# An output projection's row split moved into an earlier tile, and its last six columns' low parts made by two engines in turn

## The chip, the cores and the metric

The kernel runs on one core of a Trainium2 chip. Its engines work side by side, each on its own list of instructions: TensorE (PE; matrix products), VectorE (DVE), ScalarE (ACT), GpSimd (POOL) and SyncE (SP), which here only issues transfers. They wait for each other through semaphores. The metric is the device time of one execution in microseconds (us).

## What is computed

One inference step of a one-layer encoder for 512 prompt tokens and 64 sample tokens, 576 in all:

```
proj = rmsnorm(x) @ w_in
o_r  = rwkv7_mixer(proj[:, :R_PROJ])        # per head a scan over tokens
o_m  = mamba2_mixer(proj[:, R_PROJ:])       # chunked SSD
h    = x + concat([o_r, o_m]) @ w_out       # the output projection
h    = h + peer_ffn(rmsnorm(h))             # top-16 of 128 x 128 experts per head
y    = rmsnorm(h)
```

The change lies in the mixers' last part and in the product with w_out; both are float32.

## The kernel before

**A float32 product** is made as three products of rounded parts: each operand is copied to a rounded high part (ScalarE), and the low part is what is left over (a subtraction on VectorE or GpSimd). `three_products` (L121) multiplies high by high, high by low and low by high.

**The mixer** (`mix`, L739) takes the tokens in five tiles, four of 128 and one of 64 (LAST). `tile_parts` (L640) writes out one order of parts for all engines: A1 to A5 prepare a tile, B1 turns its rows, L1 to L6 double a triangular inverse level by level (L1 to L5 in the last tile), B5 solves and updates the state, C1 to C4 norm and scale the output. The A parts of the next tile and the C parts of the tile before stand between the levels. Products go to eight PSUM banks in turn (`Banks`, L702): a job may start when the job eight places ahead of it has been taken out of its bank, by ScalarE or VectorE as `mixer_jobs` (L668) says.

**The output projection** has eight columns c of 128 output rows, each a sum over eight row tiles dt of `om`, the mixers' output, which stands in the later residual `res_x`.

- Its first half (tokens 0 to 287) is done inside the mixer, between the parts of the last tile, in 16 pieces. Piece p is half of the sum of column p // 2: 12 products (`out_piece`, L869; `out_pieces`, L661, says which part takes which piece). VectorE adds each piece to x, which SP loads over `om` (`out_add`, L882; `out_loads`, L950). The rows' high parts are eight copies on ScalarE in B1 of the last tile (L1317); their low parts are eight subtractions on VectorE in L1 (L1582). A column's weights come through two raw buffers and four places for high and low parts; the places are memory of the mixer whose last reader `out_split_high` (L851) waits for, as column 2 for the product `yd` at the end of level 2.
- Its second half (tokens 288 to 575) is `project_out` (L1662), after the block of the mixer ends and all engines have met. All eight columns are loaded and split again: high parts on ScalarE, the low parts of columns 0 and 1 on VectorE, of 2 to 7 on GpSimd. Meanwhile ScalarE squares the first half's sums and VectorE adds the squares up (`AddNorm`, L319); TensorE sums them over partitions (`pe_sums`), ScalarE takes the root, VectorE inverts it and scales (`dve_invert`, `dve_scale`), and ScalarE and VectorE split the normed rows for the routing's products. The second half's squares are summed the same way after its last column; the first score products of the routing (L1882) follow.

After that the kernel routes (`route`), spreads the gates and runs the experts, all bound to TensorE's order.

## Time and profile before

| | us |
|---|---|
| median of three runs | 2471.6 (2470.35 to 2476.43) |
| the profiled execution: time | 2467.47 |
| its span | 2465.7 |
| TensorE busy in the span | 2377.1 (96%) |
| VectorE, ScalarE, GpSimd busy | 1575.9, 958.1, 615.3 |
| last tile of the mixer after B1's start | 446.3 to 517.2 |
| second half of the projection, to the second sum of squares | 517.2 to 558.5 |
| first score products of the routing | 573.8 |

Busy shares are averages over very different stages. The mixer is a weave of short steps on four engines, while all after 573.8 us is a row of products on TensorE. What a change in a stage is worth is read from the pauses of that stage and from what ended them.

### The profile page before, as it was taken

What the parts mean: (1) busy time and instruction counts of PE and PEld (TensorE: products, weight loads), DVE (VectorE), ACT (ScalarE), POOL (GpSimd) and SP (SyncE); (2) the same over time, 40 slices, a digit from 0 to 9 for tenths busy, and PEclk for the clock granted to TensorE, in tenths of its full rate; (3) what the DMA queues carried; (4) which work ended last, traced back from release to release, by engine and by line L of the source; (5) the groups of instructions that cost most, each with busy time, mean ns of one, the idle gap of its engine ahead of it and who ended that gap; (6) DMA issues with size and microseconds to landing.
All of it is one profiled execution on the core that took longest, in us unless ns stands there. A gap on an engine that the chain in (4) does not pass through costs nothing.

```text
span 2465.7 us, 50425 instructions
## 1 busy us (share of the span) xinstructions
PE 2377.1 (96%) x20030; PEld 2326.6 (94%) x20030; DVE 1575.9 (64%) x2908; ACT 958.1 (39%) x1858; POOL 615.3 (25%) x302
## 2 busy tenths in 40 slices
PE   8997888889999999999999999999999999999998
PEld 7996777888999999999999999999999999999998
DVE  5545666567798959999454445444554455777776
ACT  4335554343333338999422222222222222222222
POOL 2434444233555551111311222112221120000000
PEclk9998999799999999999999999999999999999999
DMA  4441111242333334767623332323323323545451
GB/s 174 139 131 41 28 28 32 71 160 66 107 106 107 106 108 156 226 205 243 238 97 104 113 109 102 104 96 112 123 88 103 112 99 100 173 167 188 169 169 68
DMA packets 166351, 300.24 MB, mean 122 GB/s; under 512 B 12176, under 2 KB 103632, under 8 KB 162008
## 3 DMA queue, kind: packets, MB, share of 16 engines
q1 hardware_dynamic: 166232, 298.57, 36.4%
q8 instruction: 85, 1.39, 0.2%
q14 instruction: 34, 0.28, 0.0%
HBM read 234.23 MB, written 64.31 MB: 121 GB/s over the span
## 4 chain that ended last, share of the span: by engine, by line
PE 74%; DVE 2%; issue 1%; POOL 0%; ACT 0%; DMA 0%; SPq 0%; DVEq 0%; ACTq 0%; POOLq 0%
PE banks L123 23%; PE banks L125 23%; PE banks L124 23%; PE banks L2179 5%; PE banks L1882 1%; POOL u_low L2058 0%; DVE n_sq L340 0%; DVE n_y L300 0%; DVE gates_in L2568 0%; DMA u_raw<-arg_w_out 0%; DMA q_raw<-arg_w_q 0%; DVE res_lo L307 0%; DVE n_inv L293 0%; DVE gelu_out L2564 0%; DVE onehot_pairs L2267 0%
## 5 line engine op out<-in xcount | busy, mean ns | idle before, releaser
L123 PE MATMUL banks<-w_high,v_high 128*128 128x288 f32 x2048 | 604.0, 295 | 0.4
L125 PE MATMUL banks<-w_high,v_low 128*128 128x288 f32 x2048 | 604.3, 295 | 0.0
L124 PE MATMUL banks<-w_low,v_high 128*128 128x288 f32 x2048 | 602.9, 294 | 0.0
L123 PE MATMUL banks<-res_hi,u_high 128*128 128x288 f32 x1456 | 441.8, 303 | 10.0 <-DVE u_low L1698 7.1
L124 PE MATMUL banks<-res_lo,u_high 128*128 128x288 f32 x1456 | 429.9, 295 | 0.0
L125 PE MATMUL banks<-res_hi,u_low 128*128 128x288 f32 x1456 | 429.8, 295 | 0.0
L123 PEld LDWEIGHTS banks<-w_high,v_high 128*128 128x128 f32 x2048 | 384.1, 188 | 3.7 <-DVE w_low L2481 3.7
L125 PEld LDWEIGHTS banks<-w_high,v_low 128*128 128x128 f32 x2048 | 384.2, 188 | 0.0
L124 PEld LDWEIGHTS banks<-w_low,v_high 128*128 128x128 f32 x2048 | 384.1, 188 | 0.1
L2505 DVE TENSOR_TENSOR res_x<-banks,res_x 128x288 f32<-128x288 f32 x496 | 218.0, 454 | 250.3 <-PE banks L125 250.3
L2058 POOL TENSOR_TENSOR u_low<-u_raw,u_high 128x1024 fp32r<-128x1024 f32 x71 | 181.4, 2555 | 684.5 <-ACT u_high L2054 684.5
L2392 ACT ACTIVATE v_high<-v_raw 128x1024 fp32r<-128x1024 f32 x128 | 135.3, 1059 | 459.4 <-PE banks L125 459.4
L2476 DVE TENSOR_TENSOR gated<-gelu_out,gates_in 128x576 f32<-128x576 f32 x128 | 156.9, 1225 | 212.6 <-ACT gelu_out L2449 189.1
L123 PEld LDWEIGHTS banks<-res_hi,u_high 128*128 128x128 f32 x1456 | 274.7, 189 | 10.5 <-DVE u_low L1698 7.3
L124 PEld LDWEIGHTS banks<-res_lo,u_high 128*128 128x128 f32 x1456 | 274.7, 189 | 0.0
L125 PEld LDWEIGHTS banks<-res_hi,u_low 128*128 128x128 f32 x1456 | 274.0, 188 | 0.0
L123 PE MATMUL banks<-res_hi,q_wh 128*128 128x288 f32 x864 | 257.4, 298 | 0.4
L125 PE MATMUL banks<-res_hi,q_wl 128*128 128x288 f32 x864 | 254.9, 295 | 0.0
L124 PE MATMUL banks<-res_lo,q_wh 128*128 128x288 f32 x864 | 254.8, 295 | 0.0
L2481 DVE TENSOR_TENSOR w_low<-gated,w_high 128x576 fp32r<-128x576 f32 x128 | 189.0, 1477 | 54.6 <-ACT w_high L2441 54.6
L2267 DVE TENSOR_TENSOR onehot_pairs<-numbers,cur_keys 128x896 f32<-128x896 f32 x144 | 195.4, 1357 | 14.5 <-PE banks L2179 13.7
L2396 DVE TENSOR_TENSOR v_low<-v_raw,v_high 128x1024 fp32r<-128x1024 f32 x128 | 156.6, 1225 | 43.5 <-ACT v_high L2392 43.5
(391 smaller groups left out, 4213.8 us busy)
## 6 DMA issues: line engine op xcount, KB each, us to landing
v_raw<-arg_v SPq DMA_DIRECT2D x128, 512.0 KB, 3.8
scratch_gates<-gate_stage SPq DMA_DIRECT2D x18, 2048.0 KB, 7.8
gates_in<-scratch_gates SPq DMA_DIRECT2D x32, 1152.0 KB, 7.0
u_raw<-arg_u SPq DMA_DIRECT2D x35, 1024.0 KB, 5.6
q_raw<-arg_u SPq DMA_DIRECT2D x38, 512.0 KB, 3.6
scratch_hidden<-gelu_ahead SPq DMA_DIRECT2D x56, 288.0 KB, 2.3
gelu_out<-scratch_hidden SPq DMA_DIRECT2D x56, 288.0 KB, 2.9
in_raw<-arg_w_in SPq DMA_DIRECT2D x25, 512.0 KB, 4.6
```

The source lines that it names most:

```text
L123: pe.matmul(out, ah, bh, start=first, stop=False)
L124: pe.matmul(out, ah, bl, start=False, stop=False)
L125: return pe.matmul(out, al, bh, start=False, stop=last)
L1882: ins = pe.matmul(bank[0:T, (n % 4) * P:(n % 4 + 1) * P], qT[:, c % 2, tok:tok + T], keys[:, c % 2, :], start=True, stop=True)
L2058: pool.tensor_tensor(self.lo[:, jj % 2], self.raw[:, jj // 2, jj % 2], self.hi[:, jj % 2].bitcast(F32), ALU.subtract).then_inc(self.low, 1)
L2179: ins = pe.matmul(core.psum[:, g % BANKS, t * P:(t + 1) * P], pair[:, g % SLOTS, t, :], pair[:, g % SLOTS, FOUR + t, :], start=True, stop= ...
L2267: dve.tensor_tensor(pair[:, g % SLOTS, 0:n, :], bc(iota[:, :], 1, [P, n, N_KEYS]), bc(cur[:, g].rearrange("p a t -> p (a t)")[:, 0:n], 2, ...
L2392: act.activation(vh[:, q], v_raw[:, q], ACT.Copy).then_inc(v_high, 1)
L2396: dve.tensor_tensor(vl[:, q], v_raw[:, q], vh[:, q].bitcast(F32), ALU.subtract).then_inc(v_low, 1)
L2476: dve.tensor_tensor(prod[:, jj % 2, :], gelu[:, jj % 2, :], gates[:, par, :, jj], ALU.mult).then_inc(prod_done, 1)
L2481: dve.tensor_tensor(wl[:, par, jj, :], prod[:, jj % 2, :], wh[:, par, jj, :].bitcast(F32), ALU.subtract).then_inc(w_low, 1)
L2505: dve.tensor_tensor(x, core.psum[:, 4 + k % 4, 0:HALF], x, ALU.add).then_inc(out_added, 1)
```

## The change

- The rows' split moves from the last tile to B5 of the fourth: ScalarE copies between taking om and taking u, VectorE subtracts before it takes the state; column 0's high and low part go with it. Column 1's are made in B1 and L1.
- The pieces move: 0 behind B5's last product of the fourth tile, 1 behind B1 of the last, 2 and 3 in L2, 4 in L3, 5 in L4, 6 in C4 as before, 7 and 8 in L5, 9 and 10 in B5, 11 to 15 in C1.
- At the end of the mixer's loads SP also loads raw columns 0 to 2 for the second half, to where `u.raw` will lie, once piece 9 and the eighth low part are done.
- The second half begins with columns 6 and 7, whose high and low parts stay in place from the mixer, and takes columns and rows in the order 6, 7, 0 to 5. Only columns 0 to 5 are split again. Their low parts are made strictly in turn (each waits for the one before): 0, 2 and 4 on VectorE, 1, 3 and 5 on GpSimd. Column 4's stands on VectorE ahead of its fourth residual add.
- The first half's sum of squares moves behind the third column.

The diff, without context lines and without the passing of `raw_ahead` and of the row order to `AddNorm`:

```diff
@@ -350,6 @@ ahead of MixParams
+
+
+OUT_ORDER = (DT - 2, DT - 1, *range(DT - 2))
@@ -660,9 @@ out_pieces
 def out_pieces(part, i):
...
-if i == NT - 1:
-    return {"L2": (0, 1), "L3": (2, 3), "L4": (4, 5), "L5": (7, 8), "B5": (9,), "C1": tuple(range(10, 16))}.get(part, ())
-return (6,) if (part, i) == ("C4", NT - 2) else ()
+return {NT - 2: {"B5": (0,), "C4": (6,)},
+        NT - 1: {"B1": (1,), "L2": (2, 3), "L3": (4,), "L4": (5,), "L5": (7, 8), "B5": (9, 10),
+                 "C1": (11, 12, 13, 14, 15)}}.get(i, {}).get(part, ())
@@ -687,7 @@ mixer_jobs
-        one[3:3] = pieces
+        if i == NT - 1:
+            one[3:3] = pieces[1:]
+            one[1:1] = pieces[:1]
+        else:
+            one += pieces
+    elif part == "B1":
+        one += pieces
@@ -844,6 @@ mix
+    core.wout_kept = [(w_hi[n], w_lo[n]) for n in (2, 3)]
+    core.wout_raw_ahead = raw_ahead
@@ -959,6 @@ mix, SP: end of out_loads
+                sp.wait_ge(core.wout_low, DT)
+                job_done(sp, "wo9", LAST)
+                for c in range(3):
+                    sp.dma_start(raw_ahead[:, c + 1], a["w_out"][c]).then_inc(core.wout_loaded[c], 16)
@@ -1105,6 @@ mix, PE: end of b1
+                for p in out_pieces("B1", i):
+                    out_piece(pe, p)
@@ -1207,6 @@ mix, PE: b5, after y
+                if i == LAST:
+                    out_piece(pe, out_pieces("B5", i)[0])
@@ -1224,8 @@ mix, PE: b5, after u
-                for p in out_pieces("B5", i):
-                    out_piece(pe, p)
+                if i == LAST:
+                    out_piece(pe, out_pieces("B5", i)[1])
@@ -1233,6 @@ mix, PE: end of b5
+                if i == LAST - 1:
+                    out_piece(pe, out_pieces("B5", i)[0])
@@ -1310,12 @@ mix, ACT: end of b1
-                    a_over(act, LAST)
-                    b.wait_taken(act, "or", 2)
-                    b.wait_taken(act, "om", 2)
-                    for dt in range(DT):
-                        act.activation(o_hi[:, dt], om[:, dt, 0:HALF], ACT.Copy).then_inc(core.o_high, 1)
-                    out_split_high(act, 0)
+                    out_split_high(act, 1)
@@ -1340,7 @@ mix, ACT: level
             def level(n):
                 def run(i, tok, T, rc, xc):
...
-                        for c in {2: (1,), 3: (2,), 4: (3, 4), 5: (5, 6)}.get(n, ()):
+                        for c in {3: (2,), 4: (3, 4), 5: (5, 6)}.get(n, ()):
@@ -1359,6 @@ mix, ACT: b5, after om
+                if i == LAST - 1:
+                    a_over(act, LAST)
+                    b.wait_taken(act, "or", 2)
+                    b.wait_taken(act, "om", 2)
+                    for dt in range(DT):
+                        act.activation(o_hi[:, dt], om[:, dt, 0:HALF], ACT.Copy).then_inc(core.o_high, 1)
+                    out_split_high(act, 0)
@@ -1548,6 @@ mix, DVE: b1, after s0d
+                for p in out_pieces("B5", i - 1)[0:1] if i == LAST else ():
+                    out_add(dve, p)
@@ -1559,6 @@ mix, DVE: end of b1
+                for p in out_pieces("B1", i):
+                    out_add(dve, p)
@@ -1575,14 @@ mix, DVE: level
                 def run(i, tok, T, rc, xc):
...
-                    if i == LAST and n == 1:
-                        b.wait_taken(dve, "mz", LAST)
-                        for dt in range(DT):
-                            dve.wait_ge(core.o_high, dt + 1)
-                            dve.tensor_tensor(o_lo[:, dt], om[:, dt, 0:HALF], o_hi[:, dt].bitcast(F32),
-                                              ALU.subtract).then_inc(core.o_low, 1)
...
-                        for c in {1: (0,), 2: (1,), 3: (2,), 4: (3, 4), 5: (5, 6)}[n]:
+                        for c in {1: (1,), 3: (2,), 4: (3, 4), 5: (5, 6)}.get(n, ()):
@@ -1619,8 @@ mix, DVE: b5
             def b5(i, tok, T, rc, xc):
...
-                for p in out_pieces("B5", i):
-                    out_add(dve, p)
+                    for p in out_pieces("B5", i):
+                        out_add(dve, p)
+                if i == LAST - 1:
+                    b.wait_taken(dve, "mz", LAST)
+                    for dt in range(DT):
+                        dve.wait_ge(core.o_high, dt + 1)
+                        dve.tensor_tensor(o_lo[:, dt], om[:, dt, 0:HALF], o_hi[:, dt].bitcast(F32),
+                                          ALU.subtract).then_inc(core.o_low, 1)
+                    out_split_low(dve, 0)
@@ -1664,21 @@ project_out
-    KEPT = DT - 2
-    more_h = core.sb("wout_wh", [P, KEPT, DT * P], F32R, ctx=ctx)
-    more_l = core.sb("wout_wl", [P, KEPT, DT * P], F32R, ctx=ctx)
+    AGAIN = DT - 2
+    more_h = core.sb("wout_wh", [P, AGAIN - 2, DT * P], F32R, ctx=ctx)
+    more_l = core.sb("wout_wl", [P, AGAIN - 2, DT * P], F32R, ctx=ctx)
...
     def raw(c):
-        return u.raw[:, c % 4 // 2, c % 2]
+        place = (c + 1) % 4
+        if c < 3:
+            return core.wout_raw_ahead[:, place]
+        return u.raw[:, place // 2, place % 2]
...
     def wh(c):
+        if c >= AGAIN:
+            return core.wout_kept[c - AGAIN][0]
...
     def wl(c):
+        if c >= AGAIN:
+            return core.wout_kept[c - AGAIN][1]
@@ -1695,89 @@ project_out
     def split_low(eng, c):
...
+        eng.wait_ge(w_low, DT + c)
...
     def sp_out(sp):
-        for c in range(4):
-            load(sp, c)
+        load(sp, 3)
...
+            pair = slice(OUT_ORDER[2 * n], OUT_ORDER[2 * n] + 2)
...
-            sp.dma_start(acts.x[:, 2 * n:2 * n + 2, cols], a["x"][:, 2 * n:2 * n + 2, cols]).then_inc(core.x_in[n], 16)
-        for c in range(4, DT):
+            sp.dma_start(acts.x[:, pair, cols], a["x"][:, pair, cols]).then_inc(core.x_in[OUT_ORDER[2 * n] // 2], 16)
+        for c in range(4, AGAIN):
...
-        sp.wait_ge(w_low, 2 * DT)
+        sp.wait_ge(w_low, DT + AGAIN)
...
     def pool_out(pool):
-        pool.wait_ge(w_low, DT + 2)
-        for c in range(2, DT):
+        for c in range(1, AGAIN, 2):
...
     def pe_out(pe):
-        for c in range(DT):
-            pe.wait_ge(w_low, DT + c + 1)
-            if c >= 4:
-                pe.wait_ge(added, c - 3)
-            for dt in range(DT):
-                if c == 0:
-                    pe.wait_ge(low, DT + dt + 1)
+        for k, c in enumerate(OUT_ORDER):
+            if c < AGAIN:
+                pe.wait_ge(w_low, DT + c + 1)
+            if k >= 4:
+                pe.wait_ge(added, k - 3)
+            for n, dt in enumerate(OUT_ORDER):
+                if k == 0:
+                    pe.wait_ge(low, DT + n + 1)
...
-                ins = three_products(pe, bank(c), wh(c)[:, w], wl(c)[:, w], acts.hi[:, dt, cols],
-                                     acts.lo[:, dt, cols], dt == 0, dt == DT - 1)
+                ins = three_products(pe, bank(k), wh(c)[:, w], wl(c)[:, w], acts.hi[:, dt, cols],
+                                     acts.lo[:, dt, cols], n == 0, n == DT - 1)
...
-            if c == 1:
+            if k == 2:
...
     def act_out(act):
-        for dt in range(DT):
-            if dt == 6:
-                split_high(act, 0)
+        for dt in OUT_ORDER:
...
-        split_high(act, 1)
-        split_high(act, 2)
+        for c in range(3):
+            split_high(act, c)
...
-        for c in range(3, DT):
+        for c in range(3, AGAIN):
...
-        for c in range(DT):
-            act.wait_ge(added, c + 1)
-            norm.act_square(act, 1, c)
-            if c == 1:
+        for k in range(DT):
+            act.wait_ge(added, k + 1)
+            norm.act_square(act, 1, k)
+            if k == 2:
...
-            if c == 2:
...
-            if 3 <= c < 7:
-                for dt in range(2 * c - 6, 2 * c - 4):
+            if 3 <= k < 7:
+                for dt in range(2 * k - 6, 2 * k - 4):
...
     def dve_out(dve):
-        for dt in range(DT):
-            if dt == 6:
-                split_low(dve, 0)
-            dve.wait_ge(high, DT + dt + 1)
+        for n, dt in enumerate(OUT_ORDER):
+            dve.wait_ge(high, DT + n + 1)
...
-        split_low(dve, 1)
+        split_low(dve, 0)
+        split_low(dve, 2)
...
-        for c in range(DT):
+        for k, c in enumerate(OUT_ORDER):
+            if k == 3:
+                split_low(dve, 4)
...
-            dve.wait_ge(done, c + 1)
-            dve.tensor_tensor(x, bank(c), x, ALU.add).then_inc(added, 1)
-            if c >= 2:
-                norm.dve_add(dve, 1, c - 1)
-            if c == 2:
+            dve.wait_ge(done, k + 1)
+            dve.tensor_tensor(x, bank(k), x, ALU.add).then_inc(added, 1)
+            if k >= 2:
+                norm.dve_add(dve, 1, k - 1)
+            if k == 2:
...
-            if 3 <= c < 7:
-                for dt in range(2 * c - 6, 2 * c - 4):
+            if 3 <= k < 7:
+                for dt in range(2 * k - 6, 2 * k - 4):
...
-                for dt in range(2 * c - 6, 2 * c - 4):
+                for dt in range(2 * k - 6, 2 * k - 4):
```

## Rows read from the trace of the kernel before

**Rows 1.** The page's head.

```profile
span 2465.7 us, 50425 instructions
```

**Rows 2.** Windows: stretch, length; busy us (instructions) by engine; clock, DMA.

```profile
428.30:435.90 7.60, 7.60 (x42) 7.53 (x43) 5.00 (x5) 1.88 (x4) 3.82 (x3) 0.56 0.00 0
...
443.00:459.40 16.40, 12.28 (x129) 11.35 (x130) 10.89 (x24) 7.26 (x17) 0.00 (x0) 0.50 0.13 37
...
466.39:469.37 2.98, 2.98 (x15) 2.70 (x13) 0.00 (x0) 2.08 (x3) 0.00 (x0) 0.55 0.52 181
...
472.16:473.94 1.78, 1.78 (x14) 1.62 (x12) 1.78 (x4) 0.00 (x0) 1.70 (x2) 1.00 0.00 0
...
573.80:2450.00 1876.20, 1871.86 (x14261) 1862.78 (x14260) 1228.09 (x2315) 702.38 (x1335) 404.04 (x158) 1.00 0.40 132
```

**Rows 3.** Timeline, TensorE: start, us, instruction, [idle before, what ended it].

```profile
446.30 1.09 PE L1092 MATMUL banks<-ident,a_r_hat 64*128 64x64 f32 x8 [1.57 <-DVE state_tmp L1628]
...
452.14 1.11 PE L1082 MATMUL banks<-mT_inv_blocks 64*64 64x64 f32 x8 [1.89 <-DVE mT_inv_blocks L1561]
...
464.39 0.68 PE L1082 MATMUL banks<-level,mT_inv_blocks 64*64 64x64 f32 x8 [1.62 <-DVE level L1475]
...
498.43 0.46 PE L1241 MATMUL banks<-ident,y_mamba 64*128 64x64 f32 x4 [2.13 <-POOL y_mamba L1437]
...
523.00 0.61 PE L123 MATMUL banks<-res_hi,u_high 128*128 128x288 f32 x1 [7.14 <-DVE u_low L1698]
...
558.55 1.07 PE L345 MATMUL banks<-n_sq,ones 128*128 128x288 f32 x2 [4.87 <-DVE n_sq L340]
```

**Rows 4.** Timeline, ScalarE and VectorE: fourth tile's wait, the o rows' split.

```profile
440.67 0.60 ACT L1265 ACTIVATE u_sol<-banks 128x512 f32<-128x512 f32 x1 [5.15 <-PE banks L1191]
...
448.55 2.76 ACT L1317 ACTIVATE wout_o_hi<-res_x 128x288 fp32r<-128x288 f32 x8
...
444.77 0.86 DVE L1628 TENSOR_TENSOR state_tmp<-banks,s_mid_pairs 64x256 f32<-64x256 f32 x2 [11.43 <-PE banks L1197]
...
455.35 3.02 DVE L1582 TENSOR_TENSOR wout_o_lo<-res_x,wout_o_hi 128x288 fp32r<-128x288 f32 x8
```

**Rows 5.** Timeline, TensorE and VectorE: level 3, the mixer's last adds.

```profile
471.14 1.09 PE L1082 MATMUL banks<-mT_inv_blocks 64*64 64x64 f32 x16
...
472.80 1.21 DVE L867 TENSOR_TENSOR wout_hi_lo_c<-pm_in,wout_hi_lo_c 128x1024 fp32r<-128x1024 f32 x1
...
514.30 2.67 DVE L890 TENSOR_TENSOR res_x<-banks,res_x 128x288 f32<-128x288 f32 x6
```

**Rows 6.** Second half: timeline by engine, two chain rows, one load row (median landing).

```profile
517.27 2.11 ACT L1739 ACTIVATE res_hi<-res_x 128x288 fp32r<-128x288 f32 x6 [0.99 <-PEq L938]
...
530.22 3.88 ACT L1694 ACTIVATE wout_wh<-u_raw 128x1024 fp32r<-128x1024 f32 x4
...
537.57 1.06 ACT L1694 ACTIVATE wout_wh<-u_raw 128x1024 fp32r<-128x1024 f32 x1 [3.47 <-DMA u_raw<-arg_w_out]
...
538.82 1.06 ACT L214 ACTIVATE q_wh<-q_raw 128x1024 fp32r<-128x1024 f32 x1 [0.18 <-DMA q_raw<-arg_w_q]
...
541.04 1.94 DVE L293 RECIPROCAL n_inv<-n_root 128x288 f32<-128x288 f32 x1
...
543.39 2.65 DVE L340 TENSOR_TENSOR n_sq<-n_sq 128x288 f32<-128x288 f32 x1
...
524.90 2.36 POOL L1698 TENSOR_TENSOR wout_wl<-u_raw,wout_wh 128x1024 fp32r<-128x1024 f32 x1 [25.52 <-DVE u_low L1698]
...
543.35 4.96 POOL L218 TENSOR_TENSOR q_wl<-q_raw,q_wh 128x1024 fp32r<-128x1024 f32 x2
...
525.30 2.29 DVE n_sq L340
...
527.68 0.47 DVE n_sq L340
...
u_raw<-arg_w_out SPq DMA_DIRECT2D x8, 512.0 KB, 5.4
```

More of the change, by code:

```diff
@@ L324, in __init__ @@
         self.added = core.norm_sems[2]
+        self.rows = [tuple(range(DT)), OUT_ORDER]
     def slot(self, half, dt):
@@ L333, in act_square @@
             act.wait_ge(self.summed, self.b16 + 1)
-        act.activation(self.slot(half, dt), self.x(half, dt), ACT.Square).then_inc(self.squared, 1)
+        act.activation(self.slot(half, dt), self.x(half, self.rows[half][dt]), ACT.Square).then_inc(self.squared, 1)
     def dve_add(self, dve, half, dt):
@@ L736, in wait_taken, with mix @@
         eng.wait_ge(*self.order[self.number[name, i]])
-def mix(core, params, rows_of_tile, om):
+def mix(core, params, rows_of_tile, om, raw_ahead):
     nc, a = core.nc, core.a
@@ L2681, in build @@
         x = core.sb("res_x", [P, DT, TOK])
+        with ExitStack() as place:
+            core.sb("below_raw", [P, 2, DT, TOK], ctx=place)
+            raw_ahead = core.sb("wout_raw_ahead", [P, 4, DT * P], ctx=place)
         with ExitStack() as both:
@@ L2685, in build @@
             project_in(core, params, rows_of_tile)
-            mix(core, params, rows_of_tile, x)
+            mix(core, params, rows_of_tile, x, raw_ahead)
         acts = Acts(core, ctx, "res", x)
```

## The prediction

> **What bounds the kernel now.** I read the share of busy time first, then windows by stage. From 573.8 us to 2450 us TensorE is busy for 1871.9 of 1876.2 us at full clock, and the diff touches no line that runs there [rows 1, 2]. Whatever TensorE gains or loses before 573.8 us therefore shifts the end one for one, as all engines restart there from TensorE's score products. So the question is only: when do the first scores of the routing start (573.8 us)? Two stretches lie ahead of it. In the mixer's last tile (444.7 to 517.2 us) TensorE is mostly busy, with four pauses, and at half clock in two places [rows 2, 3]. In the second half of the output projection (517.2 to 558.5 us) TensorE waits 7.1 us at its start and 4.9 us at its end; the chain of waits there runs over ScalarE and VectorE, not over TensorE [rows 3, 6].
>
> **The first half, step by step.**
>
> *Splitting the o rows earlier.* ScalarE's eight copies (2.76 us) and the first column's high part (1.06 us, as the q tile's in [rows 6]) go into the fourth tile's wait for u. ScalarE idles 5.15 us there and VectorE 11.4 us, against 3.8 us and 3.02 + 1.21 us of work [rows 4, 5]. What they read is finished (VectorE's last work before its wait is the fifth tile's A5). I cost the move at nothing; without that cover it would cost 3.8 us. On SP the four x loads and the third column's load go out some 19 us earlier, into an idle queue, with nothing behind them that is due sooner.
>
> *Piece 0 before and piece 1 after B1's matmuls.* TensorE pauses there for 1.57 and 1.89 us [rows 3]. A piece takes 1.78 us at full clock and 2.98 us where the clock was mostly half [rows 2]. The granted clock stands at 0.50 from 443 us, the lower of its two levels (1.2 GHz; 1.00 is 2.4 GHz). With piece 0 TensorE has no break after the wait for u, so I take the clock to rise around 447.5 us: at most 1.3 us of delay at piece 0, given back by the transposes behind it, which then run at full rate. VectorE's masks start where they started; sum 0. Bounds: 0.5 us of gain, 1.4 us of loss. The two residual adds on VectorE wait for these pieces and hold the masks queued behind them for 0.4 us, but the next mask waits for TensorE's second block anyway.
>
> *What leaves VectorE in level 1.* Before, the eight low parts and column 0's low part stand there from 455.35 us on, 4.2 us in all, ahead of the group norm, the masks of S1 and those of level 2, and TensorE then waits 1.62 us for level 2 [rows 3, 4]. After, only column 1's low part (1.2 us) stands there: 3.0 us less, and 0.2 us more since the first level's matmuls run at full rate. Level 2's second product starts **3.2 us earlier**, at 461.2 us. TensorE has piece 2 in between and still waits 0.5 us.
>
> *The slow piece.* Before, the piece after that product took 2.98 us, now 1.78 us: **1.2 us**.
>
> *Levels 3 to 5.* The old kernel had seven pieces here (2 to 8), the new one five (4 to 8): 2 x 1.78 = 3.6 us less. But level 3 gets a **new wait**: its piece now belongs to column 2, whose low part VectorE makes in that same level. In the trace that low part ends at 474.01 us (472.80 + 1.21), while TensorE has finished the level's first products at 472.2 us [rows 5]; the high part can't come sooner, since it waits for yd's matmuls, whose operand it overwrites. TensorE waits 1.9 us, and queued behind the piece are the level's second product, st and S3. Net **1.6 us**. Level 4 keeps no wait: column 3's low part and GpSimd's scaling both end before TensorE comes to piece 6, by my line-up of the same durations.
>
> *B5 and the end.* Piece 9 fills the 2.13 us wait for GpSimd's y_mamba [rows 3], piece 10 takes the place that piece 9 had: nothing. After B5 the end is set by VectorE's norm chain and the adds behind it, six in 2.67 us [rows 5]; one add fewer: **0.4 us**. The three loads for the second half go out behind piece 9, some 18 us before the mixer ends, and SP's state stores behind them still come in time.
>
> *The clock.* In the old last tile the slow piece came some 2 us after the 1.62 us pause of level 2. The new 1.9 us wait in level 3 looks like that one, though the 2.13 us pause before y_mamba was followed by no fall that a row shows. I count one more fall in the forecast, priced by the slow piece and what followed it: **-1.5 us**. First half: 3.2 + 1.2 + 1.6 + 0.4 - 1.5 = **4.9 us** (6.4 without the fall).
>
> Here a page speaks against the step at piece 0. The trace shows that from 428.3 to 435.9 us TensorE was busy without a break at mostly half clock [rows 2], the longest such stretch; transposes stand in it. The Trainium skill, "TensorE: Matmul & The Clock Gate", Part 4, PE-mode transpose, says that transposes don't count as busy work for the clock gate in the same way. By that rule B1's transposes behind piece 0 would hold the clock down further than I assume, and the first half would give 3.3 us; by the rows' other rises it gives 4.9. That is the first rival.
>
> **The second half**, counted from the barrier (517.2 us before). TensorE's first two columns need no split now, so it starts about 1 us after the barrier (one copy on ScalarE, one low tile on VectorE) instead of 5.8 us. That is not the gain: TensorE ends its columns early and waits for the last column's squares as before (4.87 us [rows 3]). The gain goes by the chain to those squares.
>
> ScalarE's first copy began at the barrier [rows 6]. It copies eight tiles (2.76 us as in [rows 4]) to 2.85, then makes three high parts to 5.85. VectorE has its eight low tiles at 3.6, column 0 at 5.1. GpSimd takes 2.36 us for column 1 [rows 6]: 7.5. VectorE **waits for it** by the new turn order and ends column 2 at 8.75; queued behind on VectorE are the adds of squares. The first add ends at 9.2, where before it was held up behind GpSimd until 527.59 (10.4 after the barrier). From there to ScalarE's next high part were 2.7 us [rows 6], so 11.9. Then three high parts (0.97 each), and from the q tile's split to VectorE's inverse were 2.22 us (538.82 to 541.04), plus one square 0.38: the inverse starts at 17.4, against 23.84 before. The 3.5 us wait for column 7's load is gone: column 5's load goes out at 7.5, the q tile's 0.4 behind it, and at 5.4 us each [rows 6] they land by 13.4, 0.8 to 1.4 us before ScalarE wants them.
>
> From the inverse to the sum of squares on TensorE were 17.5 us (541.04 to 558.55). Two things come into it: column 4's low part on VectorE (1.2 us), and column 5's on GpSimd right behind it. An add of two SBUF tiles took 2.65 us while GpSimd made a low part, 0.47 us without [rows 6], so one more operation of VectorE is held up, 2.1 us. The sum of squares comes at 17.4 + 17.5 + 3.3 = 38.2 instead of 41.35: **3.2 us**. Bounds: 5.3 if GpSimd holds nothing up, 0 if ScalarE waits for loads as before. TensorE is done with its columns by 30, so it isn't the bound.
>
> **Sum.** 4.9 + 3.2 = 8.1 us. The profiled execution took 2467.47 us (span 2465.7), which gives 2459.4; the runs shown have a median of 2471.6 us, 4.1 above it, and the forecast for a median is 2463.5 us.
>
> **Rivals.**
> - *Half clock through level 1.* If the clock comes back only at 459 us as before, TensorE is late for level 2 and that step gives 1.6 instead of 3.2: 6.5 us, 2465.1. For it: B1's transposes, and two short pauses that remain at the masks. Against: no break longer than 1.1 us is left there.
> - *No further fall.* 9.6 us, 2462.0. For it: the 2.13 us pause that cost nothing. Beside it, GpSimd's last column clear of VectorE's adds: 2 us more, 2460.
> - *The second half gives nothing.* Column 5 and the q tile land late (each load waits for the turn before it), ScalarE's row up to the inverse slips by 3.2 us and the gain is hidden: 4.9 us, 2466.7. For it: three q loads share the queue with column 5. Against: they are issued 9 us sooner after the barrier than before.
> - *Slower.* The clock stays at half from level 3 on, since its long fillers are fewer there now and level 3 gets a pause. A piece then costs 1.2 us on 1.78, and the small products the like: some 6 us more for every 10 us of work. It decides from 13.5 us of work on (8.1 us lost), and for the 30 us from level 3 to the end of B5 it would be 18 - 8 = 10 us slower, 2481. Against: every long busy stretch of the trace brought the clock back, and behind the pause in level 3 TensorE has work without a break to the end of level 5.
>
> **Chances.** Forecast 0.35; no fall or clear adds 0.25; half clock through level 1 0.20; second half nothing 0.13; slower 0.05; anything else 0.02. A measurement of this kernel tells about 0.3%, 7.4 us, from no change. Over that lie the second case and most of the first: faster 0.52, within 0.42, slower 0.06. The range reaches from the clear adds, with 1.5 us for the spread of medians, to the case without the second half, with 3 us: 2458.5 to 2470.
>
> **What would show it.** Right: ScalarE's copies in its wait at 435.5 us; level 2's second product near 461 us; a TensorE wait of 1.9 us on VectorE's column 2 in level 3; ScalarE's first copy of the second half near 512 us; the inverse 17 to 18 us after it; three VectorE operations of over 2 us beside GpSimd. Wrong: TensorE pauses before piece 6 or piece 8, the clock at half over more than one piece, ScalarE waiting for a load, or a first score product less than 5 us earlier than 573.8 us.

## Result and profile after

| | before | after |
|---|---|---|
| median | 2470.35 us (2469.22 to 2476.43) | 2459.05 us (2454.61 to 2460.76) |
| the profiled execution, its span | 2467.47, 2465.7 us | 2454.61, 2452.8 us |
| TensorE busy in the span | 2377.1 us | 2370.3 us |

The ratio is 0.9938 (95% interval 0.9921 to 0.9956): of the 2471.6 us shown before, that is 2456.3 us, 15 us less. The two medians of the table, of five runs each, lie 11.3 us apart. Forecast were 2463.5 us, 8.1 us less, in a range from 2458.5. Direction right, size too small, range too narrow on the low side. Repeated beside other kernels, the changed kernel had ratios of 0.9944, 0.9940, 0.9979 and 0.9950, each known to about 0.002. Over the 30 and 41 executions of the two kernels' own runs the mean is 2459.5 us after and 2471.2 us before, **11.7 us**, known to about 2 us (with the executions of the kernel before that stood beside other kernels, 136 in all, it is 12.3). The first ratio was thus high in gain by luck, but the forecast is still short by some 3.6 us.

The mixer's last tile first: TensorE's pauses in the timeline after, in the columns of [rows 3].

```profile
446.37 0.68 PE L1089 MATMUL banks<-b_hatT,a_hatT 64*64 64x64 f32 x16 [0.35 <-ACT b_hatT L1287]
449.60 0.68 PE L1098 MATMUL banks<-mT_inv_blocks 64*64 64x64 f32 x8 [0.29 <-DVE mT_inv_blocks L1587]
451.32 0.67 PE L1098 MATMUL banks<-mT_inv_blocks 64*64 64x64 f32 x8 [1.05 <-DVE mT_inv_blocks L1587]
458.46 0.68 PE L1098 MATMUL banks<-level,mT_inv_blocks 64*64 64x64 f32 x8 [0.75 <-DVE level L1499]
466.62 0.40 PE L123 MATMUL banks<-wout_o_hi,wout_hi_lo_c 128*128 128x288 f32 x1 [1.83 <-DVE wout_hi_lo_c L879]
489.20 0.46 PE L1263 MATMUL banks<-ident,y_mamba 64*128 64x64 f32 x4 [0.31 <-POOL y_mamba L1461]
```

The pauses of 1.57 and 1.89 us [rows 3] have become 0.35 and 0.29 (piece 0 and piece 1 fill them), the one for y_mamba fell from 2.13 to 0.31, and the new one in level 3 is there, on column 2's low part. The clock of the same stretches (windows on TensorE: stretch, length, busy us with instructions, granted clock, DMA share, GB/s):

```profile
441.40:444.40 3.00, 3.00 (x21) 0.50 0.33 135
444.40:458.50 14.10, 11.64 (x160) 1.00 0.12 38
466.60:475.00 8.40, 8.38 (x108) 1.00 0.18 64
```

Before, the clock stood at half from 443 to 459.4 us [rows 2]; after, it is back when piece 0 ends, and no fall follows in this trace. Now the second half, the timelines of VectorE, GpSimd and TensorE from the barrier on (ScalarE's first copy is at 507.54):

```profile
511.30 1.23 DVE L1735 TENSOR_TENSOR u_low<-wout_raw_ahead,u_high 128x1024 fp32r<-128x1024 f32 x1 [0.24 <-ACT u_high L1730]
515.17 1.23 DVE L1735 TENSOR_TENSOR wout_wl<-wout_raw_ahead,wout_wh 128x1024 fp32r<-128x1024 f32 x1 [2.65 <-POOL u_low L1735]
524.71 1.95 DVE L293 RECIPROCAL n_inv<-n_root 128x288 f32<-128x288 f32 x1 [0.26 <-ACT n_root L352]
528.20 2.57 DVE L341 TENSOR_TENSOR n_sq<-n_sq 128x288 f32<-128x288 f32 x1
530.70 5.21 DVE L300 SCALAR_TENSOR_TENSOR n_y<-res_x,norms,n_inv 128x288 f32<-128x288 f32 x2
544.84 0.45 DVE L341 TENSOR_TENSOR n_sq<-n_sq 128x288 f32<-128x288 f32 x1
...
528.06 2.40 POOL L1735 TENSOR_TENSOR wout_wl<-u_raw,wout_wh 128x1024 fp32r<-128x1024 f32 x1 [5.14 <-DVE wout_wl L1735]
530.42 5.17 POOL L218 TENSOR_TENSOR q_wl<-q_raw,q_wh 128x1024 fp32r<-128x1024 f32 x2
...
545.35 1.33 PE L346 MATMUL banks<-n_sq,ones 128*128 128x288 f32 x2 [5.19 <-DVE n_sq L341]
```

The inverse starts 17.17 us after the barrier (forecast 17.4) and the second sum of squares at 545.35, 37.81 us after it (forecast 38.2, before 41.28). VectorE waits for its turn as said, and three of its operations are held up beside GpSimd: one add of squares and two scalings, which take 2.6 us each where the same ones take 0.45 and 0.47 later.

Every step of the forecast but the further fall of the clock can thus be seen in this one trace. So why the difference in time? The changed stretches cost different amounts in different executions of the same kernel, and one pair of traces does not tell that. The table holds all traces of the study. The marks are starts in the timeline: TensorE's last level of the fourth tile (invT x level), VectorE taking the fourth tile's s product, ScalarE's first copy of the second half, TensorE's first score products. No instruction of TensorE differs ahead of the s product.

| mixer, second half | last level to s product | s product to second half | second half to scores |
|---|---|---|---|
| old, old (before) | 16.5, 13.0, 16.2, 12.9, 13.0 | 72.5, 73.8, 76.3, 73.9, 76.3 | 56.5, 57.1, 57.5, 57.9, 57.2 |
| old, new | 13.1 | 76.2 | 53.3 |
| new, old | 16.3 | 69.8 | 57.6 |
| new, new (after) | 12.8, 12.7, 13.0, 12.5, 16.2 | 65.6, 65.7, 69.9, 70.8, 69.9 | 53.3 in each |
| pieces as before, new | 13.1 | 68.8 | 53.3 |
| no wait in level 3, new | 12.8, 13.0 | 63.3, 66.1 | 53.6, 53.3 |
| new, all low parts on VectorE | 16.2 | 69.8 | 45.4 |
| both of these | 12.8, 13.0 | 63.3, 66.2 | 45.4 in each |

The first figure of a cell in the rows before and after is the pair of traces seen so far. The kernel before was at its best there: 72.5 is the shortest of six traces with the old mixer (mean 74.8), 56.5 the shortest of six with the old second half (mean 57.3). After, 65.6 is the shortest of seven with the new mixer as it is (mean 68.8).

### The profile page after: what moved, and what is told of

The parts are those of the page before. It is cut to its first block, busy times and chain, and to the rows that moved or that the text cites. A ratio compares the mean times of both kernels' runs of the same rounds, so it can differ in the third digit from the quotient of the medians.

```text
span 2452.8 us, 50424 instructions
## 1 busy us (share of the span) xinstructions
PE 2370.3 (97%) x20030; PEld 2319.0 (95%) x20030; DVE 1576.0 (64%) x2909; ACT 955.2 (39%) x1856; POOL 607.8 (25%) x299
## 4 chain that ended last, share of the span: by engine, by line
PE 75%; DVE 2%; issue 1%; ACT 1%; POOL 1%; DVEq 0%; ACTq 0%; POOLq 0%
PE banks L123 23%; PE banks L125 23%; PE banks L124 23%; PE banks L2214 5%; PE banks L1917 1%; POOL u_low L2093 0%; DVE n_y L300 0%; DVE n_sq L341 0%; DVE gates_in L2603 0%; DVE res_lo L307 0%; DVE n_inv L293 0%; DVE gelu_out L2599 0%; DVE onehot_pairs L2302 0%; ACT res_hi L1774 0%; POOL u_low L1735 0%
## 5 line engine op out<-in xcount | busy, mean ns | idle before, releaser
L2302 DVE TENSOR_TENSOR onehot_pairs<-numbers,cur_keys 128x896 f32<-128x896 f32 x144 | 195.4, 1357 | 14.6 <-PE banks L2214 13.7
```

Source lines behind the costliest of these rows:

```text
L2302: dve.tensor_tensor(pair[:, g % SLOTS, 0:n, :], bc(iota[:, :], 1, [P, n, N_KEYS]), bc(cur[:, g].rearrange("p a t -> p (a t)")[:, 0:n], 2, ...
```

## The experiments

### Each half of the change alone, and both kernels again

First half alone: the whole function `project_out` as before, and in the new mixer and the norm, against after:

```diff
-        self.rows = [tuple(range(DT)), OUT_ORDER]
+        self.rows = [tuple(range(DT)), tuple(range(DT))]
...
-                    sp.wait_ge(core.wout_low, DT)
-                    job_done(sp, "wo9", LAST)
-                    for c in range(3):
-                        sp.dma_start(raw_ahead[:, c + 1], a["w_out"][c]).then_inc(core.wout_loaded[c], 16)
```

> The new mixer with the old project_out (eight columns loaded and split again, no early loads). If the steps of the prediction add up and the clock of the fourth tile differs between executions by chance: 4.9 us faster than before with one more fall of the clock, 6.4 to 6.9 us without, so a ratio of 0.998 to 0.997. If the full clock of the fourth tile (428 to 436 us) comes from the change itself: it shows full clock there again, and 8.4 to 9.7 us (ratio 0.9965 to 0.996). In both, the second half takes about 41.4 us from the barrier to the second sum of squares, as before.

Measured: 2464.87 us, ratio 0.9970 (0.9957 to 0.9983), 7.4 us less. The second half took 42.1 us to the second sum of squares.

Second half alone: the whole function `project_out` as after, with the new order of rows in the norm, and in the old mixer, against before:

```diff
+                    sp.wait_ge(core.wout_low, DT)
+                    job_done(sp, "wo9", LAST)
+                    for c in range(3):
+                        sp.dma_start(raw_ahead[:, c + 1], a["w_out"][c]).then_inc(core.wout_loaded[c], 16)
```

> The old mixer (plus the three early loads) with the new project_out. By the prediction's chain: 3.2 us faster than before, by the trace of the changed kernel 3.5 (37.85 us from the barrier to the second sum of squares against 41.35): ratio 0.9986. By the rival that the second half gives nothing: ratio 1.000 and 41 us. The mixer's last tile should look as before: level 2's second product after a pause of 1.6 us, the piece behind it slow. If the fourth tile's half clock at 428 to 436 us is the rule for the old mixer, it stands here too; if it is chance, it can be gone.

Measured: 2466.80 us, ratio 0.9984 (0.9969 to 0.9998), 4.0 us less, with 37.79 us to the second sum of squares. The rival by which the second half gives nothing falls. The two halves add up to 11.4 us, near the 11.7 us of the whole.

The two kernels unchanged:

> The changed kernel, profiled once more. If the clock in the fourth tile differs by chance, TensorE's s product of that tile ends between 441.9 us (full clock, as in the trace of the changed kernel) and 444.7 us (half clock, as before), and level 1 to level 5 keep their steps relative to it: level 2's second product 16.6 us behind it, a wait of 1.8 us in level 3. If the clock follows from the change, it ends at 441.9 us again. Ratio to before 0.9938 as measured, or 0.995 if the first measurement was lucky by the clock.

> The kernel before, profiled once more. If the clock's falls are fixed by the work: half clock from 428 to 436 us, from 443 to 459 us and at 466 to 469 us again, s product of the fourth tile at 444.7 us. If they differ by chance: another place or length, the product up to 2.8 us earlier, and a total that differs by as much. Ratio 1.000 within 0.2%.

Measured: 2457.13 us (ratio 0.9944) and 2470.96 us (0.9997). Before now had full clock ahead of its s product (13.0 us instead of 16.5), so the half clock of [rows 2] from 428 to 436 us, which came 3.5 us dearer, is no property of the code. The changed kernel repeated its 65.7 us.

### Pieces 0 and 1 back in level 2

```diff
-    return {NT - 2: {"B5": (0,), "C4": (6,)},
-            NT - 1: {"B1": (1,), "L2": (2, 3), "L3": (4,), "L4": (5,), "L5": (7, 8), "B5": (9, 10),
+    return {NT - 2: {"C4": (6,)},
+            NT - 1: {"L2": (0, 1), "L3": (2, 3), "L4": (4, 5), "L5": (7, 8), "B5": (9, 10),
...
-                if i == LAST - 1:
-                    out_piece(pe, out_pieces("B5", i)[0])
```

> The changed kernel with the pieces where they were before (0 and 1 in level 2, 2 and 3 in level 3, 4 and 5 in level 4), but with the rows' split still in the fourth tile. Theory: the two pieces around B1 are what brings the clock back at 445 us instead of 459 us. Then it stands at half from the u wait to the end of level 1 as in both traces of before, level 1 gains only by VectorE's relief, and the stretch from the s product to the barrier takes 69 to 71 us (before 72.5 and 73.8, changed kernel 65.6 and 65.7). Rival: VectorE's row split, with the pauses that it made, held the clock down; then full clock from 446 to 460 us here too, and 64 to 66 us, since level 3's new wait is gone as well.

Measured: 68.8 us from the s product to the barrier; 2464.06 us, ratio 0.9966 (0.9951 to 0.9981). TensorE's timeline and its windows:

```profile
442.07 1.08 PE L1108 MATMUL banks<-ident,a_r_hat 64*128 64x64 f32 x8 [1.57 <-DVE state_tmp L1655]
447.91 1.11 PE L1098 MATMUL banks<-mT_inv_blocks 64*64 64x64 f32 x8 [1.89 <-DVE mT_inv_blocks L1585]
...
440.54:446.50 5.96, 3.91 (x48) 0.50 0.07 27
446.50:454.50 8.00, 5.98 (x52) 0.50 0.15 49
454.50:466.00 11.50, 11.50 (x147) 0.93 0.04 15
438.90:456.00 17.10, 12.98 (x140) 0.50 0.20 65
```

The old pauses of 1.57 and 1.89 us are back, and with them the half clock from the s product to the end of level 1, though VectorE's row split is gone from there. Thus it is the two pieces that keep the clock up or bring it back, not the lighter VectorE. In all six traces with the old mixer the clock stood at half there for 17 us; in all eleven with pieces 0 and 1 at B1 it was at full 2.8 us behind the s product (in one of them, the fourth of after, it fell once more, from 9.9 to 13.3 us behind it). Against the trace before, 72.5 - 68.8 = 3.7 us are gained all the same, but that isn't VectorE's relief alone: the wait for y_mamba is filled here as in the changed kernel, and the trace before has half clock in its slow piece, which no other trace with the old mixer has.

### Level 3 without its wait

```diff
-            NT - 1: {"B1": (1,), "L2": (2, 3), "L3": (4,), "L4": (5,),
+            NT - 1: {"B1": (1,), "L2": (2,), "L3": (3,), "L4": (4, 5),
```

> The changed kernel with piece 3 moved from level 2 to level 3 and piece 4 from level 3 to level 4, so that level 3 no longer waits for column 2's low part. If the 1.83 us wait of the trace stands on the path: 1.8 us less from the fourth tile's s product to the barrier (63.8 against 65.6 us at full clock), ratio to before 0.9935 where the changed kernel has 0.9944. Rival: level 3's work only comes earlier and the time is waited for again at y_mamba (0.31 us of wait there becomes 2.1): no gain. Second rival: without the long filler in level 2 the clock falls there: 1 to 3 us worse.

Measured: 63.3 us to the barrier, 2.3 less than after's shortest; 2455.68 us, ratio 0.9945 (0.9926 to 0.9964), which the times alone can't tell from the changed kernel. In level 3, piece 3 runs at once after the first products, and y_mamba is not waited for longer:

```profile
460.58 1.09 PE L1098 MATMUL banks<-mT_inv_blocks 64*64 64x64 f32 x16
461.60 0.40 PE L123 MATMUL banks<-wout_o_hi,wout_hi_b 128*128 128x288 f32 x1
...
485.75 0.46 PE L1263 MATMUL banks<-ident,y_mamba 64*128 64x64 f32 x4 [0.26 <-POOL y_mamba L1461]
```

The wait stood on the path. Whether the clock falls behind it was the next question:

> One more look at the changed kernel. If the fall of the clock behind level 3's wait of 1.83 us depends on what the clock did in the fourth tile (half there: fall; full there: no fall, as in the four traces so far that have this wait), the stretch from the fourth tile's s product to the barrier is 69.8 us where that product ends 16.2 us after the fourth tile's last level (invT x level) begins, and 65.6 us where it ends 12.7 us after. If the two falls are independent, the pairs mix.

> The same once more: 65.6 us from the s product to the barrier without a fall, 69.8 us with one behind level 3's wait.

> One more look at the kernel before: half clock from the u wait to the end of level 1 (443 to 459 us in the first trace) again, 72.5 to 76.2 us from the s product to the barrier, 41.3 to 41.6 us from there to the second sum of squares. If the old pieces let the clock come back in level 1 now and then, it stands at full speed there and the stretch is under 70 us.

> One more look at the kernel without level 3's wait: if that wait is what the clock falls behind, no fall between 466 and 485 us here whatever the fourth tile did, and 63.3 us from the s product to the barrier. If the fall comes from elsewhere: about 67.5 us in some execution.

Measured: the changed kernel fell both times, to 69.9 and 70.8 us, with a full clock in the fourth tile from 15 to 8 us ahead of the s product: the fall doesn't need half clock there. The kernel without the wait took 66.1 us here, with a shorter fall that begins ahead of level 3, 19 us behind the s product (half clock from 469.4 to 476.1 us). Of the four traces without the wait two have this fall, 6.8 us long; with the wait five of seven fall, 24 to 26 us behind the s product and for 10 to 14 us. So a wait of 1.83 us is not needed for a fall, and the fall behind it is longer; whether it is likelier, these counts don't tell. Medians: 2459.85, 2460.52, 2473.71 and 2458.28 us; ratios 0.9940, 0.9979, 1.0002 and 0.9940. The pause and the windows behind it, in the fourth trace of after, and the fall without the wait (last row):

```profile
464.93 0.61 PE L123 MATMUL banks<-wout_o_hi,wout_hi_lo_c 128*128 128x288 f32 x1 [1.83 <-DVE wout_hi_lo_c L879]
...
456.00:464.90 8.90, 7.09 (x99) 0.96 0.01 3
464.90:477.70 12.80, 12.78 (x91) 0.50 0.13 42
477.70:493.00 15.30, 15.29 (x159) 0.99 0.33 104
...
469.40:476.10 6.70, 6.70 (x55) 0.50 0.13 29
```

The kernel before has such a place too, the wait for y_mamba. In its profiled execution no fall came behind it (first row, from the wait's end [rows 3] to the barrier). In its third trace (timeline, then windows) one did, and a shorter one in its second (last two rows):

```profile
498.40:517.20 18.80, 17.43 (x180) 1.00 0.09 29
...
499.47 0.46 PE L1241 MATMUL banks<-ident,y_mamba 64*128 64x64 f32 x4 [2.13 <-POOL y_mamba L1437]
...
500.00:507.00 7.00, 7.00 (x62) 0.54 0.01 2
507.00:513.00 6.00, 6.00 (x46) 0.50 0.00 0
...
500.45 0.46 PE L1241 MATMUL banks<-ident,y_mamba 64*128 64x64 f32 x4 [1.91 <-POOL y_mamba L1437]
...
501.80:508.60 6.80, 6.80 (x59) 0.50 0.01 2
```

Of six traces with the old mixer, five fell there, all but the first: two for 6.8 us and three for 13.7. From the product behind that wait to the barrier they take 21.9 us twice and 24.2 three times, the first 18.8, and all twelve with a changed mixer, where that wait is short and no fall comes behind it, 18.3. Of seven with level 3's wait, five fell there (70.0 us against 65.65).

These falls do not look drawn anew at each pause. In ten traces with a changed mixer the clock also falls for 3.4 us around the fourth tile's s product, behind the 0.69 us wait for u. Where that fall began 0.7 to 0.9 us ahead of the s product (four traces), none followed in levels 2 and 3; where it began 1.4 us ahead (six traces), one always did. Why its moment differs between executions, no run shows.

### All low parts of the second half on VectorE

```diff
-            for c in range(1, AGAIN, 2):
-                split_low(pool, c)
-            for c in range(2):
-                following.split_low(pool, c)
             pool.wait_ge(done, DT)
+            pool.wait_ge(following.low, 2)
...
-            split_low(dve, 0)
-            split_low(dve, 2)
+            for c in range(3):
+                split_low(dve, c)
...
-                if k == 3:
-                    split_low(dve, 4)
+                if k == 2:
+                    split_low(dve, 3)
+                if k == 3:
+                    following.split_low(dve, 0)
```

In the same loop column 4's follows behind the third residual add, column 5's ahead of the inverse, and the second q column's behind the loop.

> The changed kernel with all six columns' low parts and the two q columns' on VectorE, none on GpSimd, no wait for a turn; the second q column's stands behind the last residual add. Theory of the prediction: each of three GpSimd low parts holds up one VectorE operation for 2.1 us (2.57 and twice 2.6 us in the trace against 0.45 to 0.52), and the turn costs 2.65 - 1.2 us. Against that VectorE has 0.5 us more ahead of its inverse; from the barrier to the second sum of squares 37.8 - 6.3 - 1.4 + 0.5 = 30.6 us, where TensorE's own columns end at 29.4: 5.5 to 7.2 us less, ratio to before 0.992 to 0.9915 where the changed kernel has 0.9944. Rival: the held-up operations only wait for something that comes no sooner (ScalarE's squares, TensorE's columns): 1.4 us or less.

Measured: 30.99 us to the second sum of squares and 45.4 to the scores, 6.8 and 7.9 us less than after; 2455.37 us, ratio 0.9931 (0.9910 to 0.9953), in a trace whose mixer fell in level 3. The mean of its six executions is 4.8 us under that of the changed kernel, less than the stretch gives; so few executions don't tell whether some of it is lost elsewhere. VectorE's and TensorE's timelines:

```profile
522.58 1.23 DVE L1735 TENSOR_TENSOR wout_wl<-wout_raw_ahead,wout_wh 128x1024 fp32r<-128x1024 f32 x1
536.40 0.45 DVE L341 TENSOR_TENSOR n_sq<-n_sq 128x288 f32<-128x288 f32 x1
536.76 0.94 DVE L300 SCALAR_TENSOR_TENSOR n_y<-res_x,norms,n_inv 128x288 f32<-128x288 f32 x2
...
547.15 0.75 PE L346 MATMUL banks<-n_sq,ones 128*128 128x288 f32 x2 [0.32 <-DVE n_sq L341]
```

Without GpSimd the same three operations take 0.45 and twice 0.47 us, the turn is gone, and TensorE waits 0.32 us instead of 5.19: it is itself the bound now. It also is at full clock there (0.75 us for the first two sums, 1.33 after), which gives 1.0 us more.

### Both edits together

The diffs of the two sections above in one kernel.

> Both of the two edits together (level 3 without its wait; all low parts of the second half on VectorE). If both reasons hold and they lie one behind the other, the gains add up: 1.8 + 6.5 = 8.3 us less than the changed kernel, ratio to before about 0.991. If one of them gives nothing, its part is missing.

Measured: 2448.07 us, ratio 0.9905 (0.9882 to 0.9928).

> Level 3 without its wait and all low parts of the second half on VectorE, once more. If the 10 us over the changed kernel hold: ratio to before 0.9905, 63.3 us from the s product to the barrier (66 with a fall), 31.0 us to the second sum of squares. By the steps alone (2.3 and 6.8 us, less a fall of 2.7 us in one of three) 8.2 us over the changed kernel: 0.992.

Measured: 2447.25 us, ratio 0.9906 (0.9887 to 0.9926); 63.3 and 66.2 us in the last tile, 45.4 to the scores. It is the best version here: on the mean of its twelve executions 22 us under the kernel before and about 11 under the changed one, so the two edits stand one behind the other.

### The fourth tile's clock

> One more look at the kernel before. If the half clock ahead of the fourth tile's s product is chance, 16.2 to 16.5 us or 12.7 to 13.1 us from the start of that tile's last level (invT x level) to the s product, about as often the one as the other. If it belongs to the old mixer's order, 16.2 us. The stretch behind it 72.5 to 76.3 us in both cases.

> The same once more: 12.7 to 13.1 or 16.2 to 16.5 us ahead of the s product, 72.5 to 76.3 us behind it to the barrier, 41.3 to 42.1 us from there to the second sum of squares.

> One more look at the changed kernel: 12.4 to 13.0 us ahead of the s product (16.2 if the half clock there is chance and falls on it), then 65.6 us without or 69.8 to 70.8 us with a fall behind level 3's wait, and 37.8 us in the second half. Ratio to before 0.995, the mean of the four measurements so far.

Measured: 12.9, 13.0 and 16.2 us. The same work of TensorE in the first trace of after and in this last one (windows, columns as above):

```profile
429.18:437.00 7.82, 7.82 (x82) 1.00 0.04 6
...
429.16:437.00 7.84, 7.84 (x45) 0.58 0.00 0
```

The medians are 2469.04, 2469.65 and 2459.00 us, the ratios 0.9989, 0.9994 and 0.9950 (0.9933 to 0.9968). Ahead of the s product the half clock came in two of six traces with the old mixer and in three of twelve with a changed one. That fits chance; nothing in it goes with the one mixer or the other.

## Why the prediction was right and where it was wrong

**What bounds.** Right. Behind the first score products all is as before in this pair of traces (1891.9 and 1892.0 us to the end); the gain lies in the two stretches named.

**Row split at nothing.** Right: ScalarE's eight copies and VectorE's subtractions ran in the fourth tile's wait, and TensorE's pause for u stayed at 0.69 us.

**Pieces 0 and 1 at nothing; first rival.** The rival, half clock through level 1, falls: the clock was back before piece 0 ended, so that B1's transposes, directly behind it, ran at full rate. What I costed at 0 is what sets the clock there, as the kernel with late pieces shows. I had assumed the clock's return (447.5 us) in the 3.2 us of level 1, so the sum held: level 2's second product comes 16.53 us behind the s product, 19.62 before, **3.1 us** earlier. The Trainium skill, "TensorE: Matmul & The Clock Gate", Part 4, PE-mode transpose, says that transposes don't count as busy in the same way. The traces fit that, for B1's transposes alone did not bring the clock back in the kernel with late pieces and piece 0 did; but pauses came with them, so it isn't shown.

**The slow piece, levels 3 to 5, the adds.** Right in this pair of traces. From the s product of the fourth tile to that of the last the traces of before and after differ by 6.4 us (60.99 and 54.61), from there to the barrier by 0.5. The forecast without a fall was 6.4 in all, with 0.4 for the adds; measured 6.9. Level 3's wait was 1.83 us, forecast 1.9.

**One more fall: the step that failed.** I put -1.5 us for it. Its place was right: level 3's wait. Its size wasn't: where it came, it cost 70.0 - 65.65 = 4.4 us, because it lasts for some 10 us of piece and small products, not for one piece; and it came in five of seven traces, none of them the first, which makes 3.1 us on the mean. And I counted it on the new side alone. The old kernel's 2.13 us wait for y_mamba, which I had taken as a sign that such pauses may cost nothing, brings a fall in five of its six traces, for 3.0 us twice and 5.4 three times, 3.7 on the mean; the change shortens that very wait to 0.3 us and so takes that fall away. The slow piece, for which I counted 1.2 us of gain, is such a fall too, and the first trace alone has it (1.6 us there, 0.3 on the mean). My terms for the clock behind level 1 were thus 1.2 - 1.5 = -0.3 us, and measured on the mean are 3.68 + 0.27 - 3.14 = **0.8 us**. The steps without them came as forecast: 3.2 + 1.6 + 0.4 = 5.2 us, and 6.0 - 0.8 = 5.2 measured, for on the mean the last tile gained 74.8 - 68.8 = **6.0 us** (forecast 4.9).

**Second half.** Mechanism right in each item: the turn's wait, high part of column 3 at 11.9 us, the inverse, three held-up operations, no wait for a load. Forecast 3.2 us, in the pair of traces 3.5 to the sum and 3.2 to the scores; but over six traces the old second half took 57.3 us on the mean and not 56.5, so **4.0 us**.

**The baseline.** This is the same fault again. I saw that the profiled execution was 4.1 us under the median, added the 4.1 to the result, and so took for granted that they lie outside the changed stretches. Of the 4.1 us, 2.3 lay in the last tile (74.8 against 72.5: the fall behind the wait for y_mamba, less the slow piece) and 0.8 in the second half, and the change removed them. The means give 6.0 + 4.0 = 10.0 us where 11.7 were measured. What is left is within the error of the 11.7 and has two candidates, not settled. The s product of the fourth tile came 1.9 us earlier on the mean of all traces with a changed mixer, with a spread of 10 us and no changed instruction of TensorE ahead of it; 1.2 us of that stand at the first tile's s product already (267.9 against 269.1 us), long ahead of anything that the change touches, and are luck. And behind the score products three of the six traces with the old second half ran 1.55 us longer, each with some 3.4 us of half clock near 1220 us, and none of the twelve with the new one.

**The range** held the means and not the first ratio: it had bounds for each step, and none for the clock's spread between executions. The first ratio's 15 us have an interval of 10.9 to 19.5 and so take in the 11.7; what they have above it is luck. In the pair of traces seen, whose spans differ by 12.9 us, the luck shows: 2.8 us of it lie ahead of the fourth tile's s product, in products of TensorE that the change leaves alone.

## What to carry to other kernels

Sum a change from one profile, but ask of each stretch whether that execution was typical of it: a profile that lies 4 us under its median is good somewhere, and if that somewhere is the stretch that changes, the gain is larger than the sum. A pause of TensorE has two prices, its own length and the chance of a slow clock behind it; count both, on both sides of the change. And a helper engine can cost the helped one more than the work itself: a low part that VectorE makes in 1.2 us cost it 2.1 us when GpSimd made it beside it.

## What the runs showed of the hardware

- The granted clock of the same code differs between executions. TensorE was at half clock (1.2 GHz) from 15 to 8 us ahead of the fourth tile's s product in five of eighteen traces and at full (2.4 GHz) in the others, with 16.2 to 16.5 us against 12.5 to 13.1 from the last level to that product. Behind a pause of 1.83 us it fell in five of seven traces, behind one of 1.9 to 2.1 us in five of six, and then stayed at half for 6.8 to 13.7 us while TensorE was busy without a break. Even behind the 0.69 us wait for u it fell in seventeen of eighteen traces.
- What brings the clock back isn't settled by these traces. In the first trace of after it was back 2.7 us into piece 0, with TensorE busy without a break for 5.5 us since the wait for u; behind level 3's wait it was back only after some 12 to 13 us of unbroken work, and with pauses between (the kernel with late pieces) after 17 us at half.
- Each of three GpSimd subtractions of 128x1024 in a row held up exactly one VectorE operation until about its own end, so three in a row cost VectorE some 6.3 us. The Trainium skill, "SBUF — State Buffer", SBUF: two separate sides, calls this an exclusive lock on a shared port pair; the traces agree, with 2.57 us against 0.45 for the same add.
